# A feed-forward output projection by seven products in three blocks on eight cores

### What is the reference?

```python
D_MODEL = 2048; D_FF = 5632          # 44 blocks of 128
def _layer(x, c, ...):
    ...                               # two mixers, merged into x
    h2 = _rms(x, g_ffn) * (1 + sc_f) + sh_f
    gate, up = jnp.split(h2 @ w_ffn_in, 2, axis=-1)
    x = x + gt_f * ((jax.nn.silu(gate) * up) @ w_ffn_out)
...
y = _rms(x, g_final)
```

### What does the change do?

The feed-forward stage is cut into blocks of 16, 16 and 12 pairs. For the two blocks of 16, the output projection goes by pairs of output blocks (`mp`): the first pair in the old form with 16 matmuls per tile, tile by tile; the other seven by seven products of quarters, with `act` (16 channel blocks by 1088 columns) as the right-hand matrix. The last block keeps the old form, with 12 matmuls per tile. DVE makes the sums of `act` in the places of the sums of `h`, which the queue of SyncE has stored to DRAM once and loads again after each such output projection. DVE also makes weight sums for each panel, the sums of products, and eight residual updates of 272 columns per pair (`residual_quarter`). The 16 places of `act` take in the fourth slot of the ring, from pair 12 on; the ring then has three. The last block's panels: three in the ring and five in the place of `h`.

```diff
-FFN_BLOCKS = [(0, 11), (11, 22), (22, 33), (33, 44)]
-NF = 11
+FFN_BLOCKS = [(0, 16), (16, 32), (32, 44)]
+LAST = len(FFN_BLOCKS) - 1
+NF, NL = 16, 12
...
+        self.h_kept = nc.dram_tensor("h_kept", [3, 128, 8 * HT], BF16, kind="Internal").ap()
...
-        homes = [(X, 6144), (R2, 67456)] + [(MISC, 2176 * i) for i in range(4)] + [(SCR, 2176 * i) for i in range(4)] + [(MODS, 0)]
-        self.act = [V(arena, at, BF16, [T]) for arena, at in homes]
+        ring3 = self.ring[:, SHARED_SLOT, 0:3 * T].rearrange("p (k n) -> p k n", n=T)
+        low = [V(X, 6144, BF16, [1, T]), V(R2, 67456, BF16, [1, T]), V(MODT, 0, BF16, [2, T]), V(MISC, 0, BF16, [4, T])]
+        high = [V(SCR, 0, BF16, [4, T]), V(MODS, 0, BF16, [1, T]), ring3]
+        self.act_low, self.act_high = low, high
+        self.act = [part[:, i, :] for part in low + high for i in range(part.shape[1])]
+        assert len(self.act) == NF
+        self.act_both = [(0, low[0], high[0][:, 0:1]), (1, low[1], high[0][:, 1:2]), (2, low[2], high[0][:, 2:4]),
+                         (4, low[3][:, 0:1], high[1]), (5, low[3][:, 1:4], high[2])]
...
+        self.parts = {st: [[part[:, k, :] for k in range(8)] for part in self.h[st]] for st in self.h}
+        self.parts["o"] = [[self.act[k + i][:, o:o + HT] for i in range(8)] for o in (0, HT) for k in (0, 8)]
...
@@ -320,6 +345,8 @@
             used[SCR_SLOT] = -1
         if panels[i] == ("w_in", 20):
             del used[SCR_SLOT], used[SHARED_SLOT]
+        if panels[i] == ("w_fi", 12):
+            del used[SHARED_SLOT]
...
         if first:
             pe.wait_ge(*K.dved.after(("h11+22", st)))
+        for b in again:
+            pe.wait_ge(*K.kept["h11+22"].after(b))
         for s in (0, 1):
             claim(ba[s], *last_of("c22", s))
-            product("p1", j, s, ba[s], K.wsum[:, 2], K.h11_22, True)
+            product("p1", j, s, ba[s], K.wsum[:, 2], [K.h11_22[:, k, :] for k in range(8)], True)
         if first:
             pe.wait_ge(*K.dved.after(("h11+12", st)))
+        for b in again:
...
         for s in (0, 1):
             pe.wait_ge(*K.actd.after(("p3", j, s)))
-            product("p5", j, s, bb[s], w22, K.h11_12)
+            product("p5", j, s, bb[s], w22, [K.h11_12[:, k, :] for k in range(8)])
         if first:
             pe.wait_ge(*K.dved.after(("h21+22", st)))
+        for b in again:
+            pe.wait_ge(*K.kept["h21+22"].after(b))
         for s in (0, 1):
             pe.wait_ge(*K.dved.after(("p3+4", j, s)))
-            product("p2", j, s, bc[s], w11, K.h21_22)
+            product("p2", j, s, bc[s], w11, [K.h21_22[:, k, :] for k in range(8)])
         pe.wait_ge(*K.dved.after(("w21+22", j)))
         if first:
             pe.wait_ge(*K.dved.after(("h12-22", st)))
...
-    def act_unit(name, pan, i, t, before):
-
-        b = next_bank(name, K.evD)
+    def act_unit(name, pan, i, t, b, nk, before):
+
         o0, n = TT[t]
-        for k in range(NF):
-            if k == NF - 1:
+        for k in range(nk):
+            if k == nk - 1:
                 for nm in before:
                     pe.wait_ge(*K.evD.after(nm))
-            ins = pe.matmul(PS[:, b, 0:n], lhsT=pan[:, k, i * 128:(i + 1) * 128], rhs=K.act[k][:, o0:o0 + n], start=k == 0, stop=k == NF - 1)
+            ins = pe.matmul(PS[:, b, 0:n], lhsT=pan[:, k, i * 128:(i + 1) * 128], rhs=K.act[k][:, o0:o0 + n], start=k == 0, stop=k == nk - 1)
...
             tick("w_fi", j)
-        if b < 3:
-            for mp in range(8):
-                n, pan = next_panel("w_fo", 8 * b + mp)
-                for i in range(2):
-                    m = 2 * mp + i
-                    for t in range(3):
-                        act_unit(("fo", b, m, t), pan, i, t, last_parts(j1 - 1) if m == 0 and t == 0 else ())
-                K.panel_end[n] = ("fo", b, m, 2)
+        if b < LAST:
+            n, pan = next_panel("w_fo", 8 * b)
+            ba, bb, bc = K.banks(("fo", b, 0))
+            for (t, m), bank in zip([(t, m) for t in range(3) for m in (0, 1)], bc + bb + ba):
+                claim(bank, K.evD, ("fo", b, m, t))
+                K.bank_of[("fo", b, m, t)] = bank
+                act_unit(("fo", b, m, t), pan, m, t, bank, NF, last_parts(j1 - 1) if m == 0 and t == 0 else ())
+            K.panel_end[n] = ("fo", b, 1, 2)
+            for mp in range(1, 8):
+                seven_products(("fo", b, mp), "o", lambda what, s: (
+                    K.evD, {"c11": ("fo", b, 2 * mp, 0, s), "c21": ("fo", b, 2 * mp, 1, s), "c22": ("fo", b, 2 * mp + 1, 1, s)}[what]))
 
 
     wfl = []
     for m in range(KC):
         if m % 2 == 0:
-            if m < 8:
+            if m < 6:
                 n, pan = next_panel("w_fl", m // 2)
             else:
                 pe.wait_ge(*K.fls[m // 2].after("w"))
-                pan = K.fl[:, m // 2 - 4, :].rearrange("p (k n) -> p k n", n=256)
+                pan = K.fl[:, m // 2 - 3, :].rearrange("p (k n) -> p k n", n=256)
             wfl.append(pan)
...
@@ -991,11 +1029,13 @@
         tick("w_in", 16 + pu)
 
 
-    def third_product(j):
+    def third_product(j, free=None):
 
         _, bb, _ = K.banks(j)
         for s in (0, 1):
             act.wait_ge(*K.full.after(("p3", j, s)))
+            if free:
+                act.wait_ge(*free(s))
             act.copy(out=K.g2[s], in_=PS[:, bb[s], 0:QT]).then_inc(*K.actd.done(("p3", j, s)))
 
...
-    for j in range(PRODUCTS_FROM, 44):
-        seven_products(j)
-        tick("w_fi", j)
+    for b, (j0, j1) in enumerate(FFN_BLOCKS):
+        for j in range(max(j0, PRODUCTS_FROM), j1):
+            seven_products(j)
+            tick("w_fi", j)
+        if b < LAST:
+            for mp in range(1, 8):
+                third_product(("fo", b, mp), lambda s: K.evD.after(("up", j1 - 1, 1, s)) if mp == 1 else K.dved.after(("q", ("fo", b, mp - 1), s)))
 
 
     for m in range(KC):
...
-            dve.wait_ge(*K.evA.after(c12(s)))
+            if isinstance(j, tuple):
+                residual_quarter(j, 1, 0, s)
+                dve.wait_ge(*K.evD.after(c12(s)))
+            else:
+                dve.wait_ge(*K.evA.after(c12(s)))
             dve.tensor_tensor(out=PS[:, bb[s], 0:QT], in0=K.q[s], in1=PS[:, bb[s], 0:QT], op=ALU.subtract).then_inc(*K.dved.done(("c11", j, s)))
 
...
+        _, b, mp = j
+        m = 2 * mp + i
+        ba, bb, bc = K.banks(j)
+        bank, last = {(1, 0): (bb, "p5"), (0, 1): (bc, "p2"), (0, 0): (bb, "p7"), (1, 1): (ba, "p6")}[i, half]
+        name = ("fo", b, m, half, s)
+        o0 = half * HT + s * QT
+        n = min(QT, TP - o0)
+        psum = PS[:, bank[s], 0:QT]
+        x1 = K.x1[:, m, o0:o0 + QT]
+        gt = K.modT[:, 80 + m, 0:1]
+        dve.wait_ge(*K.full.after((last, j, s)))
+        if n == QT:
+            dve.scalar_tensor_tensor(out=x1, in0=psum, scalar=gt, in1=x1, op0=ALU.mult, op1=ALU.add).then_inc(*K.evD.done(name))
+            return
+        sample_columns(name, psum[:, n:QT], 80, m)
+        dve.scalar_tensor_tensor(out=x1[:, 0:n], in0=psum[:, 0:n], scalar=gt, in1=x1[:, 0:n], op0=ALU.mult, op1=ALU.add)
+        dve.wait_ge(*K.dved.after(name + ("t64",)))
+        dve.tensor_tensor(out=x1[:, n:QT], in0=x1[:, n:QT], in1=K.tmp64[:], op=ALU.add).then_inc(*K.evD.done(name))
+
     def residual(name, gt, m, t):
...
@@ -1669,6 +1745,64 @@
             dve.wait_ge(*K.evA.after(("gate", j, 1, s)))
             dve.tensor_tensor(out=K.halves(j, 1, s), in0=PS[:, bc[s], 0:QT], in1=K.g2[s], op=ALU.mult).then_inc(*K.evD.done(("up", j, 1, s)))
 
+    def act_sums(b, j1, what, p, home, low, high):
+
+        dve.wait_ge(*K.hs_out.after("out"))
+        dve.wait_ge(*K.full.after((p, j1 - 1, 1)))
+        for n, (k, lows, highs) in enumerate(K.act_both):
+            ins = dve.tensor_tensor(out=home[:, k:k + lows.shape[1], :], in0=lows[:, :, low:low + HT], in1=highs[:, :, high:high + HT], op=ALU.add)
+        ins.then_inc(*K.dved.done((what, ("fo", b))))
+
+    def act_12_22(b):
+
+        dve.wait_ge(*K.dved.after(("h11+12", ("fo", b))))
+        for part in K.act_high:
+            ins = dve.tensor_tensor(out=part[:, :, 0:HT], in0=part[:, :, 0:HT], in1=part[:, :, HT:T], op=ALU.subtract)
+        ins.then_inc(*K.dved.done(("h12-22", ("fo", b))))
+
+    def act_21_11(b):
+
+        dve.wait_ge(*K.full.after(("fo", b, 1, 2)))
+        dve.wait_ge(*K.dved.after(("h21+22", ("fo", b))))
+        for part in K.act_low:
+            ins = dve.tensor_tensor(out=part[:, :, HT:T], in0=part[:, :, HT:T], in1=part[:, :, 0:HT], op=ALU.subtract)
+        ins.then_inc(*K.dved.done(("h21-11", ("fo", b))))
+
+    def first_pair(b, j1):
+
+        first = ("fo", b, 1)
+        for s in (0, 1):
+            dve.wait_ge(*K.evD.after(("up", j1 - 1, 1, s)))
+        act_sums(b, j1, "h11+22", "p1", K.h11_22, 0, HT)
+        for m in (0, 1):
+            residual(("fo", b), 80, m, 0)
+        w_early(first, (0, 1))
+        act_sums(b, j1, "h11+12", "p5", K.h11_12, 0, 0)
+        for m in (0, 1):
```

(163 more changed lines are left out.)

9 lines of the change are left out of this document (5 added, 4 removed).

### Where does the old version spend its time?

How to read it: one execution, slowest core, us unless ns; L and a number is a source line. 1 busy time by engine, 2 the same in 40 slices (tenths; PEclk the granted TensorE clock), 3 DMA queues, 4 the chain that set the end, 5 groups by cost and what they waited for, 6 DMA issues and landing times.

```text
span 1821.7 us, 35433 instructions; the slowest of 8 cores (1812.2 to 1821.7 us)
## 1 busy us (share of the span) xinstructions
PE 1741.2 (96%) x13304; PEld 1240.2 (68%) x13304; DVE 908.1 (50%) x1883; ACT 372.0 (20%) x756; POOL 131.4 (7%) x197
## 2 busy tenths in 40 slices
PE   3588999999999999999999999999999999999996
PEld 1355565466777777766678866888668886688864
DVE  0501722055655555534676534665346653466567
ACT  4324201321122221112621100111001110011122
POOL 0100001000000000000000000000000000000100
PEclk9698999999999999999999999999999999999998
DMA  9999697376877666593757735452454434554335
GB/s 253 156 154 155 126 148 137 63 132 99 143 129 130 118 117 121 106 222 92 132 87 136 128 65 105 75 91 52 78 96 76 88 51 78 93 90 74 62 68 197
DMA packets 56756, 205.99 MB, mean 113 GB/s; under 512 B 3792, under 2 KB 6352, under 8 KB 56080
## 3 DMA queue, kind: packets, MB, share of 16 engines
q0 software_dynamic: 48000, 174.08, 55.5%
q1 hardware_dynamic: 8160, 29.27, 4.8%
q10 hardware_dynamic: 432, 0.38, 0.1%
HBM read 367.94 MB, written 9.84 MB: 207 GB/s over the span
## 4 chain that ended last, share of the span: by engine, by line
PE 90%; DMA 8%; DVE 1%; issue 1%; ACT 0%; POOL 0%; DVEq 0%; SPq 0%; ACTq 0%; POOLq 0%
PE PS L635 40%; PE PS L763 18%; PE PS L371 17%; PE PS L692 7%; DMA ring<-w_ada 4%; PE PS L592 3%; PE PS L486 2%; DMA ring<-w_out 2%; DMA R<-xT 1%; DMA ring<-w_in 1%; PE PS L390 1%; PE PS L406 1%; PE PS L419 0%; DVE R L1704 0%; PE PS L465 0%
## 5 line engine op out<-in xcount | busy, mean ns | idle before, releaser
L635 PE MATMUL PS<-R,ring 128*128 128x272 bf16 x3648 | 432.1, 279 | 0.2 <-DVE PS L1505 0.2
L635 PEld LDWEIGHTS PS<-R,ring 128*128 128x128 bf16 x3648 | 356.3, 98 | 66.6 <-issue 0.4
L635 PE MATMUL PS<-R,X 128*128 128x272 bf16 x2736 | 327.0, 279 | 0.2 <-DVE R L1588 0.2
L635 PEld LDWEIGHTS PS<-R,X 128*128 128x128 bf16 x2736 | 266.8, 98 | 52.2 <-issue 1.1
L371 PE MATMUL PS<-R,ring 128*128 128x363 bf16 (+2 forms) x1504 | 237.3, 319 | 2.7 <-DMA ring<-w_out 1.8
L371 PEld LDWEIGHTS PS<-R,ring 128*128 128x128 bf16 x1504 | 146.9, 98 | 88.9 <-issue 5.8
L1578 DVE SCALAR_TENSOR_TENSOR R<-PS,modT,R 128x363 f32<-128x363 f32 x160 | 95.3, 596 | 122.3 <-PE PS L763 94.5
L763 PE MATMUL PS<-SCR,ring 128*128 128x363 bf16 (+1 forms) x672 | 131.2, 318 | 0.0
L763 PE MATMUL PS<-MISC,ring 128*128 128x363 bf16 (+1 forms) x672 | 131.1, 318 | 0.0
L692 PE MATMUL PS<-R,ring 128*128 128x363 bf16 (+1 forms) x768 | 123.4, 318 | 0.0
L1460 DVE TENSOR_TENSOR X<-ring 128x1024 bf16<-128x1024 bf16 x171 | 107.7, 685 | 2.1 <-DMA ring<-w_in 1.2
(11 more groups left out here) (206 smaller groups left out, 1776.7 us busy)
## 6 DMA issues: line engine op xcount, KB each, us to landing
ring<-w_ada POOLq DMA_DIRECT2D x48, 1024.0 KB, 11.5
ring<-w_fi POOLq DMA_DIRECT2D x44, 1024.0 KB, 8.3
ring<-w_in POOLq DMA_DIRECT2D x31, 1024.0 KB, 14.2
ring<-w_fo POOLq DMA_DIRECT2D x24, 704.0 KB, 6.5
R<-xT SPq DMA_DIRECT2D x4, 2180.0 KB, 22.2
R<-xT SPq DMA_DIRECT2D x8, 1088.0 KB, 40.8
ring<-w_pab POOLq DMA_DIRECT2D x16, 512.0 KB, 10.0
yT<-R SPq DMA_DIRECT2D x16, 362.5 KB, 2.5
```

The source lines that it names most:

```text
L635: ins = pe.matmul(PS[:, b, 0:QT], lhsT=left[:, k, :], rhs=right[:, k, QT * s:QT * s + QT], start=first and k == 0, stop=k == 7, skip_group ...
```

### How long did it take before?

| | before |
|---|---|
| median of three runs | 1826.48 us (1824.39 to 2161.71) |
| the profiled execution's own time | 1823.59 us |
| its span, slowest core | 1821.7 us |
| granted TensorE clock, cores | 0.978 to 0.985 |
| busy PE / PEld / DVE / ACT / POOL | 96% / 68% / 50% / 20% / 7% |
| DMA, mean over the span | 113 GB/s |
| chain that ended last: PE / DMA / DVE | 90% / 8% / 1% |
| share of that chain, L635 (products) / L763 (output projection) | 40% / 18% |

### Did it help?

New time over old: 0.990, so faster.

The kernel after takes 1807.9 us as a median, beside 1825.7 us before: a ratio of 0.990, 95% interval 0.988 to 0.9925, so 18 us less. The prediction of 1815 us had the sign and held the time in its range; it gave away about a third of the gain, mostly to losses that did not come. The medians in this document are of all executions and the ratios of those at an undisturbed granted clock alone, since some executions of every kernel ran at a lower one and longer (before, one took 2161.71 us).

What follows compares the result with a forecast made beforehand. The prediction took TensorE as the bound and summed 1826.5 - 25.6 (products) + 3 (DVE in pairs) + 8 (first pairs) + 4 (reloads) - 1 (block changes) = 1815 us, 8 times in 10 between 1804 and 1832.

Steps and rivals of the forecast that it cites:

- main step: Output projection on TensorE: seven products save 1.8 us in each of 14 pairs of output blocks, 25.6 us in all.
- DVE (VectorE) in a steady pair: Each seven-product pair: about 11.7 us of DVE work in 13.0 us, expected to hold, with 3 us lost over 14 pairs.
- the first pairs of a block: Start of each larger block's projection: sums and subtractions of act on DVE delay TensorE 4 us per block, 8 us in all.
- the loads of the sums of h: Reloads from DRAM after each larger block's projection: the third may be late, 2 us per block, 4 us in all.
- the fewer block changes: Feed-forward stage: two block changes instead of three give back 1 us.
- both losses laid to DVE: Output projection: 3 us lost over the 14 pairs, and 8 us from the sums and subtractions of act starting each block.

### Why was the prediction right, and where its sizes were off?

**The main cause.** The kernel is 18 us faster because each of 14 of the 16 pairs of output blocks behind the two larger feed-forward blocks now takes TensorE 112 matmuls of 272 columns (12.97 us), where the old form needs 96 of about 363 columns (14.80 us). With the blocks of 16, 16 and 12 and the old projection the feed-forward stage, from its first seven-product pair to the last work of DVE, took 888.5 us beside 889.4 before, as means of the cores. With the seven products, and neither the wait for the second subtraction nor one for the loads of the sums of `h`, a core took 863.1 us. The difference, 25.3 us, is what 14 x (14.80 - 12.97) = 25.6 us had promised. The prediction's main step, 1.8 us saved in each of 14 pairs and all of it on TensorE's path, held.

**The sum on the slowest core.** Blocks alone: -0.9. Products: -25.3. Waits in the second pair of each block: +3.4. Loads of the sums of h: +4.2. That makes -18.6 us of stage. In the profiled executions the slowest core's stage began 2.2 us later than before and its last stores were 0.4 us quicker, so its span fell by 16.8 us (1821.7 to 1804.9); the medians of the times differ by 17.8.

**Step that failed: DVE (VectorE) in a steady pair (3 us of waits forecast, 0 measured).** The prediction took a pair's DVE work as 11.7 us of 13.0, by adding up mean durations, and put 3 us of waits on it. On the slowest core TensorE waited for DVE not at all in 12 of the 14 pairs, and DVE was busy 10.14 us of 13.00. The reason stands in the timeline of DVE in a steady pair (start us, us, engine, line, operation):

```profile
1152.14 0.68 DVE L1503 TENSOR_TENSOR X<-ring 128x1024 bf16<-128x1024 bf16 x1
1152.74 0.88 DVE L1533 TENSOR_TENSOR R<-PS,R 128x272 f32<-128x272 f32 x2
1153.54 0.68 DVE L1503 TENSOR_TENSOR X<-ring 128x1024 bf16<-128x1024 bf16 x1
1154.13 0.49 DVE L1642 SCALAR_TENSOR_TENSOR R<-PS,modT,R 128x272 f32<-128x272 f32 x1
...
1156.04 0.69 DVE L1503 TENSOR_TENSOR X<-ring 128x1024 bf16<-128x1024 bf16 x1
1156.64 0.79 DVE L1552 TENSOR_TENSOR PS<-R,PS 128x272 f32<-128x272 f32 x2
1157.34 0.50 DVE L1642 SCALAR_TENSOR_TENSOR R<-PS,modT,R 128x272 f32<-128x272 f32 x1
1157.75 0.22 DVE L1624 TENSOR_TENSOR tmp<-PS,modT 128x64 f32<-128x64 f32 x1
```

An addition lasts 0.68 us, but the next instruction starts 0.60 us after it; two sums of 272 columns take 0.70 us from the start of the first to the start of what follows, not 2 x 0.446; an update of 0.50 us is followed after 0.41 us. Each such instruction in a row costs 0.08 to 0.1 us less than its duration. A pair has 25 DVE instructions, most of them in a row, and their mean durations do add up to 11.7 us; DVE is busy for 10.1, and the 1.6 us between are this overlap. The Trainium skill, page "Perfetto Trace Analysis", section "Optimizing Scalar/DVE Operations", says of the access overhead that "profiled instruction latency is about twice this, since the write-acknowledgement half overlaps with the next instruction". The trace agrees that the end of one instruction lies under the next: 0.08 us of 0.684 for the additions in SBUF, 0.10 us of 0.446 for the sums with an operand in PSUM.

How near that is to a loss was measured: with three more additions per pair on DVE, 1.8 us more work, every pair waited, 0.53 us in the steady ones, and the stage grew by 11.2 us in the mean. So the first half of the sums for the last product is ready 1.8 - 0.53 = 1.3 us ahead of need. As an estimate, 1.6 us more in each pair, had durations simply added up and all of it stood ahead of that sum, would have cost 0.3 us in each of 12 pairs, about the 3 us forecast.

**Mis-sized: the first pairs of a block (8 us forecast, 3.4 measured).** The prediction named the right place, the second subtraction of `act` ahead of the sum that the last product needs, and put 4 us on each block. It was 1.7 us in each. With the subtraction left out the waits went as a whole, and the stage of a core that waited for nothing else fell from 866.6 to 863.1 us. The size failed at least in part for the same reason as above: three sums of 2.9 us were forecast and each took 2.6 us from its start to the next instruction; the two subtractions took 2.5 us each, not 2.8, and the products' sums and the residual updates before the second were shorter too. Those five alone make 1.5 us of the 2.3 us per block; how the rest divides was not measured.

**Held: the loads of the sums of h (4 us forecast).** They cost from nothing to 5.3 us by core, 2.3 us in the mean, 4.2 us on the slowest core of the profiled execution; with such a scatter, that this core came so near to the 4 us is partly luck. With the loads left out the stage took 866.6 us on all eight cores alike. Three loads of 1.1 MB go out within 4 us, land after 9.7 us as a median, and the products that need them come about 11 us after. It was the third load that came late, as forecast. The core that lost 5.3 us waited for 3.3 us only; most of the rest is that behind a wait of 3.10 us its granted TensorE clock fell, to 0.50 at the lowest, and 48 matmuls took 7.22 us instead of 5.56. The prediction had no term for this. Why the loads are late on one core and not on another was not followed up.

**Nearly held: the fewer block changes (1 us forecast).** The blocks alone brought 0.9 us.

Taken together: 25.6 - 3 - 8 - 4 + 1 = 11.6 us was forecast, and 25.3 - 0 - 3.4 - 4.2 + 0.9 = 18.6 us of stage was found. The mechanism was right; both losses laid to DVE were put too high.

### What carries over to other kernels?

When a second engine is to be filled up, cost its work by the distance from one start to the next in a stretch where its instructions follow each other, not by mean durations: here the second way made 11.7 us of 10.1. Then look for the margin at the sum that the first engine waits for last, in the order of the queue: 78% busy cost nothing, and 87% busy cost 0.5 us in each steady pair, where the added work stood ahead of that sum (the same work behind it was not tried). Look there for one-time work too: here a single subtraction of 2.5 us ahead of that sum made the whole 3.4 us that TensorE waited for DVE in these pairs.

### What did the runs show of the hardware that was not expected?

- DVE's instructions in a row overlap in the records by 0.08 to 0.1 us each, for bf16 additions in SBUF (0.684 us long, 0.60 us apart) as for f32 sums with a PSUM operand (0.446 us long, 0.35 us apart).
- Without the loads, the stage of 866.6 us was the same on eight cores to 0.03 us; all of the scatter between the cores in this stage, up to 5.3 us, came in with six DMA loads of 1.1 MB each.
- A wait can cost more than its length: behind 3.10 us of idle time TensorE's granted clock fell to 0.50 on one core, and the next 48 product matmuls took 7.22 us instead of 5.56. Length alone does not decide it here: with three more additions on DVE, all eight cores waited 3.0 us in a first pair, and on five of them the clock fell behind such a wait.
- Product matmuls whose right-hand side lies in seven separate places of SBUF went at 0.116 us each, as those on one contiguous `h` did.
